# Token transposes of an RWKV-7 chunk read from the resident rows instead of from a GpSimd staging copy

### Which function is being tuned?

```python
def step(s, inp):
    rt, wt, kt, vt, at, bt = inp
    sa = jnp.einsum('bhvk,bhk->bhv', s, at)
    s = s * wt[:, :, None, :] + sa[..., None] * bt[:, :, None, :] + vt[..., None] * kt[:, :, None, :]
    y = jnp.einsum('bhvk,bhk->bhv', s, rt)
    return s, y
```

### Which lines change?

The GpSimd copies, the view `staged` and the semaphore `po_s` go. `tokens` now reads `RW` itself. For each of the three operands and each bank it first transposes 128 adjacent elements of the odd pair's row, which end with the chunk: the chunk's 64 tokens land in partitions 64 to 127, and the 64 elements before them in partitions 0 to 63. Then it transposes the even pair's 64 tokens onto partitions 0 to 63 of the same columns. That is twelve transposes for a chunk instead of six.

```diff
-                def stage(j):
-
-                    cc = slice(j * C, (j + 1) * C)
...
-                    else:
-                        po.wait_ge(pe_f, nth(PE_F, l * NCH + j - 1, "tok"))
-                    e.tensor_copy(staged[:, 0], KA[:, :, cc]).then_inc(po_s, 1)
-                    e.tensor_copy(staged[:, 1:3].rearrange("p a h t -> p (a h) t"), R[:, 4:12, cc]).then_inc(po_s, 1)
-
-                stage(0)
...
-                    if i < LAST - 1:
-                        stage(i + 2)
...
                 def tokens(j):
 
-                    front(po_s, PO_S, j, "kv")
+                    cc, rows = bass.ds(j * C, C), RW.rearrange("p a t -> p (a t)")
                     front(dv_f, DV_F, j, "D")
-                    for a in range(3):
+                    for a, first in enumerate((RT + NP, 4, 8)):
                         for X in range(2):
-                            mm = e.transpose(tk[X][:, a * P:(a + 1) * P],
-                                             staged[:, a, 2 * X:2 * X + 2, :].rearrange("p q t -> p (q t)"), ident[:, :])
+                            at, even, odd = a * P, first + 2 * X, first + 2 * X + 1
+                            e.transpose(tk[X][:, at:at + P], rows[:, bass.ds(odd * TOK + j * C - C, P)], ident[:, :])
+                            mm = e.transpose(tk[X][0:C, at:at + P], RW[:, even, cc], ident[:, :])
                     mm.then_inc(pe_f, 1)
```

More of the change, by code:

```diff
@@ L111 @@
 PO_F = ["TA", "TB"]
-PO_S = ["bv", "kv"]
 PE_B = ["Zc", "Z", "Yc", "Z1", "Z2", "U", "S"]
@@ L196, in program @@
         diag = flat[:, 0:5 * P].rearrange("p (b t) -> p b t", t=P)
-        staged = flat[:, 0:3 * NP * C].rearrange("p (a h t) -> p a h t", a=3, h=NP)
         with ExitStack() as s1:
@@ L339, in program @@
         po_b = sem("po_b")
-        po_s = sem("po_s")
         ac_r, dv_r = sem("ac_r"), sem("dv_r")
@@ L577, in _ @@
                             bonus_rest((3, 5, 8, 11).index(2 * it + s))
-                def stage(j):
-                    cc = slice(j * C, (j + 1) * C)
-                    if j == 0:
-                        for name in ("kt3", "bt3", "ke1"):
-                            po.wait_ge(pre_dve, pre(PRE_DV, l, name))
-                    else:
-                        po.wait_ge(pe_f, nth(PE_F, l * NCH + j - 1, "tok"))
-                    e.tensor_copy(staged[:, 0], KA[:, :, cc]).then_inc(po_s, 1)
-                    e.tensor_copy(staged[:, 1:3].rearrange("p a h t -> p (a h) t"), R[:, 4:12, cc]).then_inc(po_s, 1)
-                stage(0)
                 for s in range(2):
```

### What does the profiler show before the change?

The page is one execution under the profiler, slowest core; times in us unless marked ns, Lnnn a source line. Parts: engine busy times, 40 slices in busy tenths (PEclk is TensorE's granted clock), DMA queues, the critical chain, the costliest instruction groups (busy, mean ns, idle before and its releaser), DMA issues.

```text
span 1640.6 us, 40498 instructions
## 1 busy us (share of the span) xinstructions
PE 1610.7 (98%) x17981; PEld 1568.9 (96%) x17981; DVE 955.0 (58%) x1474; ACT 681.9 (42%) x1071; POOL 593.6 (36%) x345
## 2 busy tenths in 40 slices
PE   7999999999999999999999999999999999999997
PEld 6999989989999999999999999988999999999997
DVE  4579646666566305666537894566656660266643
ACT  5455356663433213333344644566443331233332
POOL 5345422123343434343334453131234343343431
PEclk9999999999999999999999999999999999999999
DMA  4222210002323322223232222000232232223331
GB/s 141 75 72 82 70 42 4 4 22 78 91 78 95 89 75 78 87 81 98 79 90 65 78 78 72 11 4 4 59 90 78 84 104 74 75 79 89 92 91 58
DMA packets 218863, 115.39 MB, mean 70 GB/s; under 512 B 9332, under 2 KB 216450, under 8 KB 218690
## 3 DMA queue, kind: packets, MB, share of 16 engines
q1 hardware_dynamic: 218610, 112.79, 24.3%
q10 hardware_dynamic: 80, 0.02, 0.0%
HBM read 109.27 MB, written 3.53 MB: 69 GB/s over the span
## 4 chain that ended last, share of the span: by engine, by line
PE 95%; ACT 2%; DVE 1%; issue 1%; DMA 0%; SPq 0%; DVEq 0%; ACTq 0%
PE ps L652 38%; PE ps L651 38%; PE ps L885 2%; PE ps L888 2%; PE ps L882 2%; PE ps L849 1%; PE ps L1024 1%; PE ps L656 1%; PE ps L781 1%; PE ps L1006 1%; PE ps L670 1%; PE ps L861 1%; PE ps L950 1%; PE ps L942 1%; PE ps L1163 0%
## 5 line engine op out<-in xcount | busy, mean ns | idle before, releaser
L547 POOL TENSOR_TENSOR wlo<-raw,whi 128x1024 fp32r<-128x1024 f32 (+1 forms) x186 | 503.0, 2704 | 758.1 <-ACT whi L1261 758.0
L1261 ACT ACTIVATE whi<-raw 128x1024 fp32r<-128x1024 f32 (+1 forms) x186 | 207.4, 1115 | 618.4 <-PE ps L652 618.4
L651 PE MATMUL ps<-xh,whi 128*128 128x288 f32 x1120 | 331.8, 296 | 4.5 <-DVE xl L1743 4.5
L652 PE MATMUL ps<-xh,whi 128*128 128x288 f32 x1120 | 331.5, 296 | 0.0
L651 PE MATMUL ps<-xl,whi 128*128 128x288 f32 x1120 | 330.5, 295 | 0.0
L652 PE MATMUL ps<-xl,whi 128*128 128x288 f32 x1120 | 329.1, 294 | 0.0
L652 PE MATMUL ps<-xh,wlo 128*128 128x288 f32 x1120 | 328.9, 294 | 0.0
L651 PE MATMUL ps<-xh,wlo 128*128 128x288 f32 x1120 | 328.9, 294 | 0.0
L651 PEld LDWEIGHTS ps<-xh,whi 128*128 128x128 f32 x1120 | 210.7, 188 | 6.9 <-issue 4.5
L652 PEld LDWEIGHTS ps<-xh,whi 128*128 128x128 f32 x1120 | 210.8, 188 | 0.2
L651 PEld LDWEIGHTS ps<-xh,wlo 128*128 128x128 f32 x1120 | 210.9, 188 | 0.0
(11 more groups left out here) (330 smaller groups left out, 3202.4 us busy)
## 6 DMA issues: line engine op xcount, KB each, us to landing
raw<-in_ffn_w_up SPq DMA_DIRECT2D x88, 512.0 KB, 3.8
raw<-in_w_in SPq DMA_DIRECT2D x52, 512.0 KB, 3.7
raw<-in_ffn_w_down SPq DMA_DIRECT2D x32, 704.0 KB, 4.6
raw<-in_w_out SPq DMA_DIRECT2D x16, 512.0 KB, 4.0
xin<-in_x_prompt SPq DMA_DIRECT2D x4, 512.0 KB, 6.5
out<-xin SPq DMA_DIRECT2D x8, 256.0 KB, 2.9
out<-RW SPq DMA_DIRECT2D x16, 64.0 KB, 2.2
g<-in_rwkv_g SPq DMA_DIRECT2D x2, 256.0 KB, 2.9
```

What stands on the lines that cost most here:

```text
L547: e.tensor_tensor(wlo[s][:, 0:width], raw[s][:, 0:width], whi[s][:, 0:width].bitcast(F32), ALU.subtract).then_inc(w_lo[s], 1)
L651: e.matmul(acc(out)[:, 0], lhsT, rhs[:, 0:HT], start=start, stop=stop)
L652: return e.matmul(acc(out)[:, 1], lhsT, rhs[:, HT:TOK], start=start, stop=stop)
L1261: e.activation(whi[s][:, 0:width], raw[s][:, 0:width], ACT.Copy).then_inc(w_hi[s], 1)
```

### How long did it take before?

| what | value |
|---|---|
| time, median of 3 runs | 1640.54 us (1639.13 to 1642.36) |
| profiled execution, its own time and span | 1642.36 us, span 1640.6 us |
| TensorE matmul (PE) busy | 1610.7 us, 98% |
| VectorE (DVE) busy | 955.0 us, 58% |
| ScalarE (ACT) busy | 681.9 us, 42% |
| GpSimd (POOL) busy | 593.6 us, 36% |
| share of TensorE in the chain that ended last | 95% |
| transposes L861 | 108, 0.273 us each (median) |
| GpSimd copies L587, L588 | 18 of 0.398 us and 18 of 0.674 us (medians) |

### What was predicted before the run?

The prediction took TensorE's in-order queue in the recurrent part as the chain. Over 13.6 chunks, 1.6 us each gave 22 us, or 9 us without the alternation price; weighed to 19 us, this made 1660 us, range 1648 to 1676 us.

### Faster or slower?

The kernel now needs 0.59% more time.

| | before | after |
|---|---|---|
| time, median | 1640.37 us (1639.13 to 1642.36, 6 runs) | 1650.27 us (1648.85 to 1650.89, 6 runs) |
| span of the profiled execution | 1640.6 us | 1648.8 us |
| GpSimd busy | 593.6 us | 575.1 us |
| TensorE matmul busy | 1610.7 us | 1621.6 us |
| granted TensorE clock, share of full speed | 0.996 | 0.995 |

The changed kernel is 9.9 us slower by the medians; the ratio is 1.0059, with a 95% interval of 1.0046 to 1.0073. The forecast was 1660 us, in a range of 1648 to 1676: the direction and the engine were right, the size was twice too large.

A forecast was written before the change was run, and what follows sets the result against it.

The forecast's parts named there:

- TensorE's queue is the chain, and the added transposes lie on it: Recurrent part, nine chunks in each of two layers: TensorE runs almost without a gap and gets six more transposes per chunk, 108 in all.
- GpSimd's copies are off the path: Recurrent part: TensorE never waited for GpSimd's two copies of a chunk, so about 1.07 us of GpSimd per chunk leaves off the path.
- The opposite outcome that the prediction named: ScalarE's queue releases the next level in nearly every chunk and VectorE gains a few tenths: 1637 us; chance of faster 0.03.
- A step between 128 and 64 output partitions costs 0.20 us: Token transposes: shapes alternate at every step, twelve take 2.4 us instead of 0.81, 1.6 us more per chunk, 29 us over 18.
- Chunks in which ScalarE is late swallow the delay: Where table load and exponential delay the token copy, about two chunks of nine and part of a third, TensorE's delay disappears.
- The branch of the prediction that was given less weight: Token transposes without an alternation price: 6 x 0.12 = 0.7 us per chunk, 13 us over 18, of which 9 us arrives.
- the alternation: Token transposes switching tile shape at every step, between 128 and 64 output partitions, priced at 0.20 us a step.
- the one with the wrong price: Token transposes with shape changes priced: 13.6 chunks x 1.6 us = 22 us arriving at the end, weighed somewhat more.

### Why the forecast had the right cause and twice the size

The cause of the slowdown is the six additional transposes for a chunk on TensorE's queue. Put into the kernel before by themselves, with GpSimd's copies kept, they made 1650.58 us of 1639.99; the whole change made 1650.27 of 1640.37. With two of the six left in the changed kernel it took 1642.88 us, beside 1640.5 us before.

- TensorE's queue is the chain, and the added transposes lie on it: right. The twelve take 1.45 us where the six took 0.81, so 0.64 us for each of 18 chunks, 11.5 us, of which 9.9 reached the end.
- GpSimd's copies are off the path: right. GpSimd's busy time fell by 18.5 us, and the time with the copies kept differs from the time without them by 0.3 us. The opposite outcome that the prediction named, 1637 us because VectorE gains when the copies are gone, did not come: VectorE was busy for 955.0 us before and 957.1 us after. One VectorE product took up to 1.13 us before and 0.75 us at most after, but it took 0.75 us at most also with the copies kept and the six transposes added.
- A step between 128 and 64 output partitions costs 0.20 us, so that the twelve take 12 x 0.20 = 2.4 us: wrong, and this step made the forecast. They take 0.11 us each, 1.45 us in all with a first step of 0.16 and a last one of 0.20 us. The 0.20 us had been read where a matmul of 128 input partitions (rows) and 128 output partitions (columns) is followed by one of 64 and 64 behind a semaphore wait, so that three things change together; I laid it on the output partitions. Regrouped so that the output partitions change once and not eleven times, the kernel took 1651.06 us, no less. With a matmul of 64 rows put behind each pair, and no wait between, it took 1687.13 us, 0.40 us more for a pair whose rows change there and back, of which the step from 128 rows to 64 was 0.20 us at the same 64 columns. In the kernel before, too, a matmul of 128 rows and 64 columns is followed, with no wait, by one of 64 and 64 after 0.20 us, once in each chunk. So the price goes with a change of rows, which the change did not add between its transposes. The Trainium skill, TensorEngine Tiling (Array Packing), section Key Properties, says that a change of tiling mode drains TensorE. The traces fit this for 128 rows against 64, by the longer step (0.20 us and not 0.11), and show no such cost between 128x128 and 128x64; whether those two are different modes to the engine they do not tell.
- Chunks in which ScalarE is late swallow the delay, so that 13.6 of 18 count: the mechanism was right and its size too large. A delay can vanish only in a wait that exists. TensorE's wait for the powers behind the late token copy came in two chunks of each layer, and by the starts of the matmuls around it the queue lost 0.36 and 0.56 us there. That loss is gone after the change; 1.8 us in all were swallowed, about a sixth of what was added and not a quarter. With two of the six additional transposes, 0.22 us for a chunk, each of these places lost 0.22 us less. My sum looked at how long the copy itself came late, and not at how long TensorE, which has level 1 and a part of the solve to do in between, stood still for it.
- The branch of the prediction that was given less weight, 9 us without a price for the alternation (13.6 x 0.7 is nearer 9.5), came near to 9.9 us, partly by luck, as its two errors offset each other: a price of 0.7 us in place of 0.64, and 13.6 chunks in place of some 15 worth. The forecast of 19 us lay between this branch and the one with the wrong price.

The profiled executions differ by 8.2 us and not by 9.9. In the changed one the first token step came at 208.04 us, in the other at 210.35, ahead of the transposes that the change touches, so 10.5 us came behind it. From the first to the last token step of each layer, eight chunks with 8 x 0.64 = 5.1 us added, the changed kernel took 4.4 and 4.6 us longer.

### What carries over to other kernels?

Work taken from an idle engine and put on the one whose queue is the chain costs nearly its full number of steps, however small they are: 9.9 of 11.5 us here. Count the waits that TensorE has behind them, in us from start to start, to know what can be swallowed. Before a gap between two instructions is laid on one property, look at what else changes there. Here input rows, output partitions and a wait changed together; the trace of the kernel before held a pair that differs in rows alone, with the same 0.20 us, and it would have warned against laying the price on the output partitions.

### What did the runs show of the hardware?

- An f32 transpose shows as one instruction and takes a step of 0.11 us for 128 columns of the identity, with 128 or with 64 output partitions; a plain f32 matmul of the same size shows as two instructions, about 0.25 us (1.53 us for six, up to the start of the matmul behind them).
- Half the output partitions save no time in these transposes: the 64-token one takes as long a step as the 128-element one, 0.11 us.
- Going from 128 input partitions to 64 and back added 0.40 us to a pair of transposes, the small matmul between included, with no wait; the step from 128 to 64 alone took 0.20 us.
